# Token mixers of a two-layer trunk: the levels of the triangular inverse evacuated by ScalarE, gated attention placed inside them, another order at the mixers' end

### What does this kernel compute?

```python
xn = _rms_norm(h, mix_norm_g[layer])
za, zb, zc, zd = _split(xn @ w_in[layer], SEGMENTS)
ya = _mixer_dilated(za, ...)   # A: softmax attention, q and k normalised per head
yb = _mixer_conv(zb, ...)      # B: u * sigmoid(gate), causal conv of width 31, layer norm, silu
yc = _mixer_rwkv7(zc, ...)     # C: delta rule, per-head layer norm, + bonus, * g
yd = _mixer_gla(zd, ...)       # D: gated linear attention in chunks of 64, rms norm, * silu(og)
h = h + concatenate([ya, yb, yc, yd]) @ w_out[layer]
hn = _rms_norm(h, ffn_norm_g[layer])
h = h + (_swiglu(hn, ...) if layer % 2 == 0 else _moe(hn, ...))
```

### Which lines change?

- The mask of each level also keeps the diagonal, and the identity is added to the triangular matrices ahead of the levels. So a level's products are the new X and XT themselves: ScalarE copies them out of PSUM, where VectorE added them to the old ones before.
- Mixer D runs between the levels: scores after level 2, chunk contributions after level 3, output after level 4. ScalarE makes the four masked copies of q, and copies and squares D's output; VectorE did so before. ScalarE squares A's q and k, which GpSimd did before.
- C's gain, shift and gate are folded ahead, in level 2; the gain and shift of B's norm go into the silu's scale and bias.
- The output projection takes the parts in the order D, C, A, B; B's norm now runs last. Softmax attention's scores use half-height products without zero padding. PSUM banks and buffers are moved to suit.
- GpSimd's convolution waits for the sigmoid of the gate alone, no longer for C's decayed r as well. ScalarE evacuates two of the projection units before the C gates.

```diff
-    put("lvl", np.stack(lv, 1).astype(np.float32))
+    put("lvl", np.stack([m | (r == q) for m in lv], 1).astype(np.float32))
...
 # ScalarE
+                def level(l):
+                    k, n = LEVELS * L + l, (LEVELS - 2) * L + l - 1
+                    for g in range(2):
+                        part = slice(4 * g, 4 * g + 4)
+                        if 0 < l < LEVELS - 1:
+                            e.wait_ge(sem("C_px"), 2 * n + g + 1)
+                            act(X[:, part, :], four(5 + g), ACT.Copy).then_inc(sem("C_xs"), 1)
+                        e.wait_ge(sem("C_p"), 2 * k + g + 1)
+                        act(XT[:, part, :], four((5 if l == 0 else 3) + g), ACT.Copy).then_inc(sem("C_x"), 1)
...
+                level(1)
+                z_evac(L, 18)
+                hi(e, unit(L, 23))
+                e.wait_ge(sem("D_qd"), L + 1)
+                for q in range(4):
+                    ins = act(qx[:, q, :], qd, ACT.Copy, scale=C("head32", q, q + 1))
+                ins.then_inc(sem("D_qx"), 1)
+                e.wait_ge(sem("D_ktr"), L + 1)
+                act(kltok, bank[2][:, 0:S].rearrange("p (t c) -> p t c", t=T), ACT.Copy).then_inc(sem("D_ktok"), 1)
...
+                level(4)
+                z_evac(L, 21)
+                square_A(1)
+                tables(SET_SILU)
+                act(ogD, ogD, ACT.Silu).then_inc(sem("D_silu"), 1)
+                tables(SET_LN_EXP)
+                e.wait_ge(sem("D_o"), L + 1)
+                act(sqD, two(2), ACT.Square).then_inc(sem("D_sq"), 1)
+                act(oD, two(2), ACT.Copy).then_inc(sem("D_oc"), 1)
+                hi(e, unit(L, 26))
+
+                level(5)
...
 # TensorE, in a level
                     for g in range(2):
                         e.wait_ge(sem("C_m1s"), 2 * k + g + 1)
-                        if g == 1 and l == 0:
-                            e.wait_ge(sem("C_bvs"), L + 1)
-                        if g == 0 and l == 0:
-                            e.wait_ge(sem("D_abs"), L + 1)
+                        if l > 0:
+                            e.wait_ge(sem("C_x"), 2 * (k - 1) + g + 1)
...
-                    if l < LEVELS - 1:
+                    if 0 < l < LEVELS - 1:
                         zs_upto(L, 17 + l, 18 + l)
+                    if l == 1:
+                        e.wait_ge(sem("D_qd"), L + 1)
+                        for t in range(T):
+                            ins = e.transpose(bank[2][:, t * P:(t + 1) * P], kl[:, t * P:(t + 1) * P], ident)
+                        ins.then_inc(sem("D_ktr"), 1)
+                    elif l == 2:
+                        e.wait_ge(sem("D_qx"), L + 1)
+                        e.wait_ge(sem("D_ktok"), L + 1)
+                        for t in range(T):
+                            mm(bank[(2, 7)[t]][:, :], kd[:, t * P:(t + 1) * P], qx[:, :, t * P:(t + 1) * P],
+                               start=True, stop=True).then_inc(sem("D_att"), 1)
...
 # GpSimd
                 e.wait_ge(sem("B_sig"), L + 1)
-                e.wait_ge(sem("C_rh"), L + 1)
                 ch(e.tensor_tensor(hB[:, :, CW - 1:], uB, gB, ALU.mult))
...
-                e.wait_ge(sem("C_o"), 2 * (L + 1))
-                for n in range(2):
-                    e.tensor_tensor(sqA[:, 2 * n:2 * n + 2, :], qkA[:, 2 * n:2 * n + 2, :],
-                                    qkA[:, 2 * n:2 * n + 2, :], ALU.mult).then_inc(sem("A_sq"), 1)
...
 # VectorE, in a level
-                        tt(mats[:, 4 * g:4 * g + 4, 2, :], bank[3 + g][:, :].rearrange("p (a c) -> p a c", a=4),
+                        part = slice(4 * g, 4 * g + 4)
+                        tt(X[:, part, :] if l == 0 else mats[:, part, 2, :],
+                           bank[3 + g][:, :].rearrange("p (a c) -> p a c", a=4),
                            over4(C("lvl", l * P, (l + 1) * P)), ALU.mult).then_inc(sem("C_m1s"), 1)
-                    for g in range(2):
-                        e.wait_ge(sem("C_p"), 2 * k + g + 1)
-                        four = slice(4 * g, 4 * g + 4)
-                        if l == 0:
-                            e.wait_ge(sem("C_m1s"), 2 * k + g + 1)
-                            tt(X[:, four, :], X[:, four, :], mats[:, four, 2, :], ALU.add)
-                        elif l < LEVELS - 1:
-                            tt(X[:, four, :], X[:, four, :], bank[5 + g][:, :].rearrange("p (a c) -> p a c", a=4),
-                               ALU.add)
-                        tt(XT[:, four, :], XT[:, four, :],
-                           bank[(7, 2)[g]][:, :].rearrange("p (a c) -> p a c", a=4), ALU.add)\
-                            .then_inc(sem("C_x"), 1)
...
-                        for q in range(4):
-                            ins = ts(qx[:, q, :], qd, C("head32", q, q + 1), None, ALU.mult)
-                        ins.then_inc(sem("D_qx"), 1)
...
 # TensorE, at the mixers' end
+                project(L, 0)
+                e.wait_ge(sem("A_p"), T * L + 1)
+                turn_p(0, 1)
+                e.wait_ge(sem("A_p"), T * (L + 1))
+                turn_p(1, 6)
+                turn_p(2, 7)
                 project(L, 1)
...
+                e.wait_ge(sem("B_acc"), L + 1)
+                e.wait_ge(sem("C_ln"), L + 1)
+                mm(bank[2][:, :], blk, acc, start=True, stop=True).then_inc(sem("B_mean"), 1)
+                e.wait_ge(sem("B_xc"), L + 1)
+                mm(bank[2][:, :], blk, sqB, start=True, stop=True).then_inc(sem("B_var"), 1)
                 project(L, 2)
                 project(L, 3)
```

More of the change, by code:

```diff
@@ L275, in build, with attD, pt @@
         ad = Area(arena, free_at + 4 * S)
-        dl, eb, enb = ad(S), ad(S), ad(S)
+        eb, dl, enb = ad(S), ad(S), ad(S)
         qd, kd, kl = qkD[:, 0, :], enb, dl
[L278 to L285, removed]
+        rsD, sqD = qx[:, 0:2, :], qx[:, 2:4, :]
+        SD = Area(arena, 8 * P)(NCH - 1, GROUP)
+        assert (8 * P + (NCH - 1) * GROUP) <= 7 * (S + 1)
+        kltok = Area(arena, st_at + NCH * PAIRS * P)(T, P)
+        cm, oD = alr[:, 0, 0, :], alr[:, 0]
+        sqA = (spare[:, :, :], Area(arena, free_at + 5 * S)(PAIRS, S))
+        qn, kx = qkA[:, 0:2, :], qkA[:, 2:4, :]
+        def attD(t):
+            return xnf[:, 2 + 2 * t:4 + 2 * t, :].rearrange("p a (b c) -> p (a b) c", b=2)
         aa = Area(arena, free_at)
         s0, s1 = aa(4, P), aa(4, S)
-        pt = Area(arena, st_at)(12, P)
+        def pt(n):
+            return mats[:, n % 4, n // 4, :]
         acc, sqB = uB, hB[:, :, 0:S]
@@ L338, in w_part, with g_psum, f_psum, two @@
             return bank[3 + i][:, :].rearrange("p (t m q v) -> p t m q v", t=T, m=2, q=2)[:, :, :, q, :]
-        G_BANK = (7, 2, 1)
-        O_BANK = (4, 6)
+        def g_psum(c):
+            return bank[(7, 2, 1)[c]][:, 0:GROUP]
+        S_BANK = ((1, 5), (6, 7))
+        def f_psum(c):
+            return bank[5][:, (c - 1) * GROUP:c * GROUP]
+        def two(b):
+            return bank[b][:, :].rearrange("p (i s) -> p i s", i=PAIRS)
+        def four(b):
+            return bank[b][:, :].rearrange("p (a c) -> p a c", a=4)
         def con_D(c):
@@ L443, in first_ring @@
                     if i == RAW:
-                        sp.wait_ge(sem("y_D"), layer + 1)
+                        sp.wait_ge(sem("C_oc"), layer + 1)
                     load(first + i, RAW if i < RAW else RING, first + i)
@@ L584, in mixers @@
                 act(dl, dl, ACT.Exp, scale=1.0 / 16).then_inc(sem("D_exp"), 1)
-                zs_upto(L, 17, 21)
-                z_evac(L, 21)
+                level(1)
[7 more added lines that the diff above has]
+                act(kltok, bank[2][:, 0:S].rearrange("p (t c) -> p t c", t=T), ACT.Copy).then_inc(sem("D_ktok"), 1)
+                level(2)
+                z_evac(L, 19)
+                square_A(0)
+                hi(e, unit(L, 24))
+                level(3)
+                z_evac(L, 20)
+                hi(e, unit(L, 25))
+                level(4)
+                z_evac(L, 21)
+                square_A(1)
[7 more added lines that the diff above has]
+                level(5)
+                for n in range(2):
+                    e.wait_ge(sem("A_ms"), 2 * L + n + 1)
+                    act(sqA[n], two((1, 6)[n]), ACT.Ln, bias=C("eps", 0, 1)).then_inc(sem("A_ln"), 1)
+                for n in range(2):
+                    e.wait_ge(sem("A_ln"), 2 * L + n + 1)
+                    act(sqA[n], sqA[n], ACT.Exp, scale=-0.5).then_inc(sem("A_rs"), 1)
+                z_evac(L, 22)
                 e.wait_ge(sem("C_w"), L + 1)
@@ new lines, in mixers @@
+                e.wait_ge(sem("C_var"), L + 1)
+                act(yc2, two(2), ACT.Ln, bias=C("eps", 1, 2)).then_inc(sem("C_ln"), 1)
+                e.wait_ge(sem("C_ln"), L + 1)
+                act(yc2, yc2, ACT.Exp, scale=-0.5).then_inc(sem("C_rs"), 1)
+                softmax(1)
+                y_high(L, 1, "y_C")
+                for n, b in enumerate((1, 6, 7)):
+                    e.wait_ge(sem("A_tr"), 3 * L + n + 1)
```

(140 more changed lines are left out.)

308 lines of the change are left out of this document (96 added, 212 removed).

### What does the profiler show before the change?

How to read it: one execution, slowest core, us unless ns; L and a number is a source line. 1 busy time by engine, 2 the same in 40 slices (tenths; PEclk the granted TensorE clock), 3 DMA queues, 4 the chain that set the end, 5 groups by cost and what they waited for, 6 DMA issues and landing times.

```text
span 1461.9 us, 22113 instructions
## 1 busy us (share of the span) xinstructions
PE 1366.0 (93%) x7094; PEld 1141.9 (78%) x7094; DVE 1128.0 (77%) x1363; ACT 896.3 (61%) x1214; POOL 178.6 (12%) x139
## 2 busy tenths in 40 slices
PE   7978879999989788889999999999999999999996
PEld 6878668888878785678878788788788787887884
DVE  5687656555466876569899898898998998988986
ACT  5521254444355212547877787778778777878774
POOL 0199300000001993000000000000000000000000
PEclk9999989999999999879999999999999999999998
DMA  9312225555442122249999999899999899998995
GB/s 322 113 58 71 69 107 179 185 182 188 143 142 89 58 75 71 101 138 349 347 333 347 353 336 340 330 372 332 338 356 347 328 357 351 329 350 318 375 334 204
DMA packets 97523, 355.25 MB, mean 243 GB/s; under 512 B 10960, under 2 KB 11360, under 8 KB 97344
## 3 DMA queue, kind: packets, MB, share of 16 engines
q1 hardware_dynamic: 97104, 352.99, 66.6%
q0 software_dynamic: 368, 1.57, 0.3%
HBM read 352.69 MB, written 1.84 MB: 243 GB/s over the span
## 4 chain that ended last, share of the span: by engine, by line
PE 86%; DVE 10%; ACT 2%; issue 1%; DMA 0%; SPq 0%; DVEq 0%; ACTq 0%
PE bank L771 72%; PE bank L1130 2%; DVE wlo L362 2%; PE bank L1080 2%; PE bank L907 1%; PE bank L900 1%; PE bank L1141 1%; PE bank L763 1%; DVE arena L1367 1%; DVE arena L1411 1%; PE bank L890 0%; PE bank L1200 0%; DVE arena L1392 0%; DVE xsq L1263 0%; ACT xsq L480 0%
## 5 line engine op out<-in xcount | busy, mean ns | idle before, releaser
L362 DVE TENSOR_TENSOR wlo<-raw,whi 128x1024 fp32r<-128x1024 f32 x464 | 568.6, 1247 | 85.5 <-ACT whi L357 80.6
L357 ACT ACTIVATE whi<-raw 128x1024 fp32r<-128x1024 f32 x464 | 488.3, 1059 | 171.2 <-DMA raw<-in_wst 83.7
L771 PE MATMUL bank<-whi,xhi 128*128 128x512 f32 (+1 forms) x1008 | 403.6, 400 | 3.2 <-DVE xlo L1292 1.7
L771 PE MATMUL bank<-whi,xlo 128*128 128x512 f32 (+1 forms) x1008 | 389.5, 386 | 0.0
L771 PE MATMUL bank<-wlo,xhi 128*128 128x512 f32 (+1 forms) x1008 | 387.5, 384 | 0.0
L362 DVE TENSOR_TENSOR wlo<-arena,whi 128x1024 fp32r<-128x1024 f32 x200 | 243.8, 1223 | 76.2 <-ACT whi L357 73.8
L357 ACT ACTIVATE whi<-arena 128x1024 fp32r<-128x1024 f32 x200 | 210.5, 1057 | 66.8 <-PE bank L771 59.3
L771 PEld LDWEIGHTS bank<-whi,xhi 128*128 128x128 f32 x1008 | 190.5, 189 | 41.0 <-issue 2.9
L771 PEld LDWEIGHTS bank<-whi,xlo 128*128 128x128 f32 x1008 | 190.2, 189 | 39.5
L771 PEld LDWEIGHTS bank<-wlo,xhi 128*128 128x128 f32 x1008 | 191.1, 190 | 36.1 <-issue 1.9
L771 PE MATMUL bank<-whi,hthi 128*128 128x512 f32 x440 | 174.8, 397 | 8.9 <-DVE htlo L1552 8.9
(11 more groups left out here) (269 smaller groups left out, 1325.1 us busy)
## 6 DMA issues: line engine op xcount, KB each, us to landing
raw<-in_wst SPq DMA_DIRECT2D x464, 512.0 KB, 5.2
arena<-in_wst SPq DMA_DIRECT2D x200, 512.0 KB, 5.0
con<-in_cons SPq DMA_DIRECT2D x1, 1414.0 KB, 10.8
h<-in_x SPq DMA_DIRECT2D x1, 1024.0 KB, 4.9
out_h<-h SPq DMA_DIRECT2D x1, 1024.0 KB, 5.2
lor<-in_lora SPq DMA_DIRECT2D x1, 768.0 KB, 12.0
ext_dram<-arena POOLq DMA_DIRECT2D x1, 768.0 KB, 6.8
bias<-ext_dram POOLq DMA_DIRECT2D x1, 512.0 KB, 5.6
```

The costliest lines, as they stand in the source:

```text
L357: e.activation(whi[:, n % HELD, :], landing(n), ACT.Copy).then_inc(sem("w_high"), 1)
L362: e.tensor_tensor(wlo[:, n % HELD, :], landing(n), whi[:, n % HELD, :].bitcast(F32), ALU.subtract).then_inc(sem("w_split"), 1)
L771: ins = mm(out_, a, b, start=start and n == 0, stop=stop_ and n == 2, skip_group_check=True)
```

### How long did it take before?

| | before |
|---|---|
| time, median of 3 (lowest to highest) | 1461.94 us (1460.48 to 1465.41) |
| the profiled execution: its time, its span | 1463.79 us, 1461.9 us |
| TensorE busy | 1366.0 us, 93% |
| VectorE busy | 1128.0 us, 77% |
| ScalarE busy | 896.3 us, 61% |
| GpSimd busy | 178.6 us, 12% |
| mean granted TensorE clock | 0.971 |
| chain that ended last, by engine | PE 86%, DVE 10%, ACT 2%, issue 1% |

### What was expected?

TensorE was taken to bound the kernel, also in the mixers where the change acts. About 14 us of gaps and some 4 us of clock gave 1462 - 18 = 1444 us, with a range of 1430 to 1457 us.

### Did it help?

New time over old: 0.9845, so faster.

The changed kernel takes 1441.59 us as the median of four executions (1437.61 to 1443.23), beside 1461.99 us for the kernel before, now also of four: a ratio of 0.9845, with a 95% interval of 0.9821 to 0.9868. The prediction was 1444 us. The profiled execution took 1440.93 us with a span of 1439.1 us.

The account below looks back on a forecast made before the run.

Parts of the forecast that it names:

- That TensorE bounds the kernel and the experts pass the gain on: Whole kernel: TensorE, busy 197.98 of 200 us in the untouched experts' stage, passes the mixers' savings on almost whole.
- The term of the gaps: Mixers of both layers: about half of TensorE's 27.6 us of idle gaps given back, 14 us.
- the windows that the forecast added up: Mixers: 100 us shown of each layer, with TensorE idle 15.0 us in layer 0 and 12.6 us in layer 1.
- The term of the clock: Mixers: with TensorE's clock at 0.90 to 0.96, some 4 us of lost clock given back over both layers.
- The term of the convolution: C gates: the earlier convolution slows VectorE's operations by an estimated 1 to 2 us a layer, given back where it ends.
- a row that priced it: Levels, before the change: four masked copies of q took VectorE 4.1 us beside GpSimd.
- ScalarE's in-order queue as a link, and D's waits inside the levels: Levels: costs set against the gains, as ScalarE's queue joins each level's chain and mixer D's waits move inside.
- the way by which 1470 us was thought possible: Levels wait for D's copies in ScalarE's queue, about 1 us in each of five, and the end gains nothing; slower 0.10.
- The end of the mixers relieved of about 8 us of VectorE work: Mixers' end: VectorE loses about 8 us of work, and mixer D's chained products move out to fill the levels' gaps.

### Why the time came out right, and its terms did not

**The main cause of the measured outcome.** The kernel became 20.4 us faster (1461.99 to 1441.59 us) because TensorE's gaps in the levels of the triangular inverse and at the mixers' end closed: its idle time there fell from 39.7 to 12.6 us, and its busy time, mostly by a higher clock, from 191.1 to 173.3 us. The levels hold 445 matmuls instead of 352 in the same 56 us, and the end, with 156 instead of 244 matmuls, shrank from 60.5 and 57.0 to 35.1 and 36.7 us. The largest part of this that a run shows by itself is that ScalarE, not VectorE, evacuates the levels: with nothing but those copies given back to VectorE, the levels took 65.5 us instead of 56.3 and the ratio to the kernel before went from 0.9845 to 0.9934, a loss of 13 us. Against the 45.7 us that the ends gained stands a loss of 23.3 us in C's gates, most of it from the convolution's early start: with the old wait restored alone, the kernel took 1421.84 us (ratio 0.9718). One removed wait cost nearly half of what the rest of the change gave, 18.6 of about 41 us.

**That TensorE bounds the kernel and the experts pass the gain on.** This held: over 200 us of the experts' stage TensorE is busy 197.98 us both before and after, and the stages of the mixers account for 21.3 of the 22.8 us by which the span became shorter.

**The term of the gaps: half of 27.6 us, 14 us.** The mechanism was right, the size too small by half for the stages it was meant for. The forecast looked at 200 us of both mixers and supposed that half of their gaps stay. Over the levels and ends, TensorE's idle time fell from 39.7 to 12.6 us, by 27.1 us. Inside the levels hardly any is left (1.5 and 2.5 us). That idle time over the whole kernel fell by 12.6 us, close to the 14 us, is because the gates, which lie outside the windows that the forecast added up, gained 17.9 us of it.

**The term of the clock: 4 us.** This was mis-sized most among the gains, and it was given without a working: in the 200 us that the forecast looked at, the clock stood at 0.90 to 0.96, which is 13 us lost. With 1,192 and 1,202 matmuls, TensorE's busy time over levels and ends fell by 17.8 us, while the granted clock went from 0.91, 0.94, 0.92 and 0.94 up to 1.00, 1.00, 1.00 and 0.95. By the clock records of the traces, 28.5 us of that busy time ran at the lower of the two levels (1.2 instead of 2.4 GHz) before and 3.4 us after. Half of the difference, 12.5 us, is an estimate of what the clock gave there; the other 5.3 us are lighter products, where the forecast had TensorE's work stay as it was. A gap is paid twice: as idle time, and as matmuls at the lower level after it. An example from the gates of the changed kernel, where TensorE waits 3.64 us for a late weight half:

```profile
86.27 0.28 PE L831 MATMUL bank<-xlo,whi 128*128 128x256 f32 x1
86.39 0.28 PE L831 MATMUL bank<-xhi,wlo 128*128 128x256 f32 x1
90.31 0.58 PE L831 MATMUL bank<-xhi,whi 128*128 128x256 f32 x1 [3.64 <-DVE wlo L378]
90.69 0.41 PE L831 MATMUL bank<-xlo,whi 128*128 128x256 f32 x1
90.90 0.41 PE L831 MATMUL bank<-xhi,wlo 128*128 128x256 f32 x1
```

Starts were 0.12 us apart before the gap and are 0.21 us apart behind it. The gates took part of the gain back: their clock fell from 1.00 and 0.95 to 0.88 and 0.84, and TensorE's busy time in them rose by 5.4 us.

**The term of the convolution: 1 to 2 us a layer, given back where it ends.** This step failed. VectorE's operations with two SBUF inputs take mostly 1.6 to 2.5 times as long beside GpSimd, in a stretch where VectorE is the chain itself. With the wait restored the gates took 34.5 us in both layers instead of 42.6 and 44.0, so the early start cost 8.1 and 9.5 us. The earlier end gave nothing back that shows: in layer 0 levels, recurrence and end took 103.7 us with the convolution begun at 57 us and 104.8 us with it begun at 70 us, in layer 1 106.3 and 104.8 us. Removing the same wait in the kernel before, with nothing else changed, cost 11 us (1475.1 us beside 1464.35 us). The forecast had the sign of this term and a row that priced it, four copies of 1082 ns beside GpSimd, but it did not ask what VectorE does in the stretch that the convolution moves into. The Trainium skill, page "SBUF — State Buffer", section "Who interferes with whom", says that a VectorE instruction with two SBUF inputs contends with a GpSimd instruction that reads SBUF, while one with at most one SBUF input, outside the two-port modes, does not. This case's trace agrees: 1.53 us for 0.68 us where both inputs lie in SBUF, 0.69 us in both kernels where one is a PSUM bank.

**Gates beyond the convolution.** Some 3 us a layer are left there with the wait restored (34.5 against 31.4 and 31.9 us). The two additions of the identity ahead of the levels, 2.7 us in layer 1 of that kernel, lie in this stretch; that they are the cause was not tried.

**ScalarE's in-order queue as a link, and D's waits inside the levels.** This was the way by which 1470 us was thought possible. It did not come: TensorE's wait for a mask fell from 9.5 to 1.5 us, and all its idle time in the levels is 1.5 and 2.5 us. Nor does D's exact place matter much: with D behind the levels the kernel took 1445.38 us (ratio 0.9862, where the changed kernel has 0.9845; the intervals overlap).

**The end of the mixers relieved of about 8 us of VectorE work.** The direction was right, and the relief larger: VectorE's busy time at the ends fell by 12.3 and 10.4 us. With about 2 us of it put back in each layer, the ends grew by 2.3 and 1.4 us and the kernel took 1446.58 us (ratio 0.9879, intervals overlapping). How much of the end's gain comes from the new order of the four parts, how much from D's products having left it, and how much from products that need no addition, stays open.

That the sum was within 3 us was luck: too small gains (18 us for about 45) met a loss that was nearly left out (2 to 4 us, supposed to come back, for about 23).

### What carries over to other kernels?

Before a GpSimd stage is started earlier, look at what VectorE does in the stretch that it moves into: beside a VectorE chain on SBUF operands that others wait for, 13 us of earlier start cost 8 to 9.5 us a layer here, while the same work moved to the end of the levels and C's recurrence cost nothing that was seen. Where TensorE waits for an evacuation and ScalarE is mostly idle, moving the evacuation can be worth more than the gap, as the room can take in later work and the clock stays up. Sum gains and losses by stage, with one experiment for each large one, since a total that is right proves none of its terms.

### What did the runs show of the hardware?

- Beside GpSimd's two-input multiplications and additions, VectorE's operations of two SBUF inputs take about double: 1.06 to 1.66 for 0.69 us (128x512), a scan 1.56 for 0.63 us (128x256), a weight subtraction 2.0 to 2.3 for 1.2 us (128x1024). An operation with one operand in PSUM stays at 0.69 us, and the eight masks out of PSUM take 4.86 us with GpSimd (changed kernel) and 4.87 us (wait restored), with GpSimd running beside both.
- One large SBUF input is not always safe. A multiplication of a 128x256 tile by a column took VectorE 1082 ns beside GpSimd (the masked copies of q), where an operation of that kind and shape takes 350 ns in the gates before GpSimd starts; one of 128x8 took 1.01 for 0.16 us.
- GpSimd pays too: a multiplication of 128x512 takes it 1.04 us at the least and up to 1.90 us beside VectorE's gates. Which of two pays can turn on who starts first: in the changed kernel VectorE's last gate multiplication began at 464.37 us and took its usual 0.69 us, and GpSimd's, begun at 464.38 us, took 1.81 us, where its kind takes 1.26 us at the least.
- ScalarE is not slowed: its copy of a weight's high part takes 1052 ns beside GpSimd and 1059 ns in the experts' stage without it, and its copies out of a PSUM bank take 0.60 us either way. The Trainium skill, page "SBUF — State Buffer", section "Who interferes with whom", says that TensorE and ScalarE have ports of their own and never wait; these rows agree for ScalarE.
